# Gathers of the sample blocks: both tables in turns, head by head

### Which function is being tuned?

```python
def _peer(h, wq, subkeys, u_tab, v_tab):          # per block of 128 tokens
    qry = (xb @ wq).reshape(PEER_BLOCK, R_HEADS, 2, HALF_KEY)
    s = jnp.einsum('prsk,snk->prsn', qry, subkeys)
    s1, i1 = lax.top_k(s[:, :, 0], PEER_TOPK)
    s2, i2 = lax.top_k(s[:, :, 1], PEER_TOPK)
    cand_s = s1[..., :, None] + s2[..., None, :]        # 16 x 16 per head
    cand_i = i1[..., :, None] * N_KEYS + i2[..., None, :]
    top_s, top_pos = lax.top_k(cand_s, PEER_TOPK)
    idx = jnp.take_along_axis(cand_i, top_pos, axis=-1)
    gate = jax.nn.softmax(top_s, axis=-1)
    u = jnp.take(u_tab, idx, axis=0)                    # 128 x 8 x 16 x 1024
    act = jax.nn.gelu(jnp.einsum('prkd,pd->prk', u, xb))
    v = jnp.take(v_tab, idx, axis=0)
    return jnp.einsum('prk,prkd->pd', gate * act, v)
```

### What was edited?

The u and v gathers of blocks 1 to 4 become one stream of 33 periods. In period n GpSimd issues the 16 u rows of head n and the 16 v rows of head n-1 in turns. Gelu and coefficients are made per head, the softmax per pair of heads. In a period VectorE takes 16 dots, adds 4 v rows of the head before (those with index 1, 5, 9, 13), makes that head's coefficients after its third dot, and routes the head that comes two periods later; TensorE adds the other 12 v rows. The merge of group B (6 steps ahead, then 3 steps in each of periods 1 to 6), its `w_out` products and its queries are placed between rows of periods 1 to 12. Block 1 has a ring of 8 slots as before, block 2 of 11, blocks 3 and 4 of 23. The sums of odd and even blocks use different PSUM banks, and one accumulator per block on VectorE instead of two. Prompt and mixers are as before.

```diff
-        ST0, ST1, ST2, MROW, U0, U1, U2, U3, XTRA, LOW = range(10)
+        ST0, ST1, ST2, MROW, U0, U1, U2, U3, XTRA, LOW, MIXED, GAP = range(12)
+        SHARED = list(range(12, len(ring)))
         RINGS = {("P", 0): [U3, XTRA, U0, U1, ST0], ("P", 1): [U3, XTRA, ST0, ST1, ST2, U2]}
-        for table in (0, 1):
-            RINGS["A", table] = [ST0, ST1, ST2, MROW, U3, XTRA, U2, LOW]
-            RINGS["B", table] = list(range(len(ring)))
+        RINGS[1] = [ST0, ST1, ST2, MROW, U3, XTRA, U2, LOW]
+        RINGS[2] = RINGS[1] + [GAP, U0, U1]
+        RINGS[3] = RINGS[4] = SHARED + RINGS[2]
+
+        PERIODS = [(e, r) for e in range(1, NB) for r in range(R_HEADS)]
+        STREAM = []
+        for n in range(len(PERIODS) + 1):
+            for i in range(TOPK):
+                if n < len(PERIODS):
+                    STREAM.append((PERIODS[n][0], 0, PERIODS[n][1] * TOPK + i))
+                if n:
+                    STREAM.append((PERIODS[n - 1][0], 1, PERIODS[n - 1][1] * TOPK + i))
         TURN_DOTS = (0, 0, 8, 12)
         LEAD = (4, 5)
         FIRST_DOTS = LEAD[0] + sum(TURN_DOTS)
         slot_of, held_before, times_in = {}, {}, {}
         in_slot, filled, turn_of = {}, [0] * len(ring), {}
...
+        for e, table, j in [(0, table, j) for table in (0, 1) for j in range(SLOTS)] + STREAM:
+            key = ("P", table) if e == 0 else e
+            own = RINGS[key]
+            k = turn_of.get(key, 0)
+            turn_of[key] = k + 1
+            s = own[k % 4 if (e, table) == (0, 0) and j < FIRST_DOTS else k % len(own)]
+            slot_of[e, table, j], held_before[e, table, j] = s, in_slot.get(s)
+            in_slot[s] = (e, table, j)
+            filled[s] += 1
+            times_in[e, table, j] = filled[s]
+
+        DVE_ROWS = {e: [i for i in range(TOPK) if i % 4 == 1] for e in range(1, NB)}
+        PE_ROWS = {e: [i for i in range(TOPK) if i not in DVE_ROWS[e]] for e in range(1, NB)}
...
+        ACC_BANKS = {1: (4, 5), 2: (6, 7), 3: (4, 5), 4: (6, 7)}
+        SCORE_BANKS = {1: (6, 7), 2: (2, 3), 3: (2, 3)}
...
+                def add_pe_row(e, j):
+
+                    pe.wait_ge(diag_ready, added(e, j))
+                    need_row(pe, l, e, 1, j)
+                    for half in (0, 1):
+                        last = mm(ps[ACC_BANKS[e][half]][:, :], diag[(added(e, j) - 1) % DIAGS], row(e, 1, j)[:, 512 * half:512 * half + 512],
+                                  start=(j == PE_ROWS[e][0]), stop=(j == SLOTS - TOPK + PE_ROWS[e][-1]))
+                    last.then_inc(rows_added, 1)
...
+                def head_of_rows(n):
+
+                    e, r = PERIODS[n - 1]
+                    if r == 0:
+                        if e == 2:
+                            w(ex[1].act, ("sc", 3))
+                        elif e > 2:
+                            w(ex[e - 2].dve, ("ffn", 1))
+                    for i in range(TOPK):
+                        if n in range(1, 7) and i in (0, 5, 10):
+                            merge_step("B", 3 * n + 3 + i // 5)
+                        if (n, i) == (7, 10):
+                            merge["B"].join(pe)
+                            mix_product("B", 0, 0)
+                        if n == 8 and i in (5, 10):
+                            mix_product("B", 1, i // 5 - 1)
+                        if (n, i) == (9, 8):
+                            to_features(resid["B"], BLOCKS["B"][0], None, HT["B"][:, 0, :])
+                        if (n, i) == (10, 0):
+                            to_features(resid["B"], BLOCKS["B"][1], BLOCKS["B"][0], HT["B"][:, 1, :])
+                            resid["B"].join(pe)
+                        if n in (10, 11) and i in (4, 8, 12):
+                            query("B", 4 * (n - 10) + i // 4 - 1)
+                        if (n, i) == (12, 8):
+                            peq["B"].join(pe)
+                            next_scores(2, 0)
+                            next_scores(2, 1)
+                        if i in PE_ROWS[e]:
+                            add_pe_row(e, TOPK * r + i)
+                    if n == 7:
+                        mix_product("B", 0, 1)
+                    if n in (10, 11):
+                        query("B", 4 * (n - 10) + 3)
+                    if n == 12:
...
-                ex[1].pe.begin()
+                for st in ex[1:] + [merge["B"], resid["B"], peq["B"]]:
+                    st.pe.begin()
                 next_scores(1, 0)
-                merge["B"].pe.begin()
...
+                for i in range(6):
                     merge_step("B", i)
...
+                for n in range(1, len(PERIODS) + 1):
+                    if n in (4, 6):
+                        next_scores(1, n // 2)
+                    if n == 14:
+                        next_scores(2, 3)
+                    if n in (16, 18, 20, 22):
+                        next_scores(3, (n - 16) // 2)
+                    head_of_rows(n)
...
+                def gelu_head(e, r):
+
+                    act.wait_ge(dot_done, e * SLOTS + TOPK * r + TOPK)
+                    ex[e].act.mark(fn(PK["gel"][:, head_slots(r)], PK["dot"][:, head_slots(r)], ACT.Gelu_apprx_tanh), ("gelu", r))
...
+                def coefficient(e, j):
+
+                    used = added(e, j) - 1 - DIAGS
+                    if used >= 0:
+                        act.wait_ge(rows_added, used + 1)
+                    fn(diag[(added(e, j) - 1) % DIAGS], C["ident"], ACT.Copy, scale=PK["coef"][:, j:j + 1]).then_inc(diag_ready, 1)
...
+                def head_of_coefficients(n):
+
+                    e, r = PERIODS[n - 1]
+                    w(ex[e].dve, ("coef", r))
+                    for i in range(TOPK):
+                        if n in range(1, 7) and i in (5, 10):
+                            gate_step("B", 3 * n + 2 + i // 5)
...
+                        if i in PE_ROWS[e]:
+                            coefficient(e, TOPK * r + i)
+                    if n in range(1, 7):
+                        gate_step("B", 3 * n + 5)
+                    if n == 7:
+                        merge["B"].join(act)
...
+                    if n in (17, 25):
+                        layernorm_act(ex[e - 1], "ln")
...
+                next_scores(1, 0)
+                softmax_pair(1, 0)
+                for i in range(6):
                     gate_step("B", i)
...
+                for n in range(1, len(PERIODS) + 1):
+                    gelu_head(*PERIODS[n - 1])
+                    if n < len(PERIODS) and n % 2 == 0:
+                        softmax_pair(PERIODS[n][0], PERIODS[n][1] // 2)
...
+                    head_of_coefficients(n)
...
                     for step in range(ROUTE_STEPS):
                         route_step(e, r, step)
                         yield
+
+            def pair_gate(e, q, step):
+
+                dk = ex[e].dve
+                fv3 = fvs_of(e)[:, pair_slots(q)].rearrange("p (r k) -> p r k", k=TOPK)
+                g3 = PK["gate"][:, pair_slots(q)].rearrange("p (r k) -> p r k", k=TOPK)
+                gs = PK["gs"][:, 2 * q:2 * q + 2]
+                if step == 0:
+                    dk.mark(tt(g3, fv3, fv3[:, :, 0:1].broadcast_to([P, 2, TOPK]), ALU.subtract), ("tops", q))
+                elif step == 1:
+                    w(ex[e].act, ("gexp", q))
+                    dk.mark(v.tensor_reduce(gs, g3, AX.X, ALU.add), ("gsum", q))
+                else:
+                    w(dk, ("gsum", q))
+                    dk.mark(v.reciprocal(gs, gs), ("grec", q))
+
+            def head_coefs(e, r):
+
+                dk, h = ex[e].dve, head_slots(r)
+                w(dk, ("grec", r // 2))
+                w(ex[e].act, ("gelu", r))
+                dk.mark(stt(PK["coef"][:, h], PK["gel"][:, h], PK["gs"][:, r:r + 1], PK["gate"][:, h], ALU.mult, ALU.mult), ("coef", r))
+
+            def add_dve_row(l, e, j):
+
+                need_row(dve, l, e, 1, j)
+                acc, c = PK["acc"][:, e % 2, :], PK["coef"][:, j:j + 1]
+                if j == DVE_ROWS[e][0]:
+                    w(ex[e].dve, ("coef", 0))
+                    last = ts(acc, row(e, 1, j), c, None, ALU.mult)
+                else:
+                    w(ex[e].dve, ("coef", j // TOPK))
+                    dve.wait_ge(axpy_done, added(e, j) - 1)
+                    last = stt(acc, row(e, 1, j), c, acc, ALU.mult, ALU.add)
+                last.then_inc(axpy_done, 1)
...
+                def head_of_dots(n, aside):
+
+                    e, r = PERIODS[n]
+                    route = iter(())
+                    if n + 2 < len(PERIODS):
+                        route = routing(PERIODS[n + 2][0], PERIODS[n + 2][1], PERIODS[n + 2][1] + 1)
+                    for i in range(TOPK):
+                        dot(l, e, TOPK * r + i)
+                        if r % 2 == 0 and i in (0, 8, 9):
+                            pair_gate(e, r // 2, (0, 8, 9).index(i))
+                        if n and i == 2:
+                            head_coefs(*PERIODS[n - 1])
```

(170 more changed lines are left out.)

173 lines of the change are left out of this document (59 added, 114 removed).

### What does the profiler show before the change?

One profiled execution on the slowest core, in us unless ns is written; L12 is line 12 of the kernel. 1 busy time (PEld: TensorE's weight loads), 2 busy tenths in 40 slices (PEclk: granted clock), 3 DMA queues, 4 the chain that ended last, 5 costly groups with the idle time before them and its releaser, 6 DMA issues.

```text
span 6373.3 us, 56154 instructions
## 1 busy us (share of the span) xinstructions
PE 4533.3 (71%) x18943; PEld 2907.6 (46%) x18943; DVE 4297.5 (67%) x8613; ACT 1383.5 (22%) x2712; POOL 3223.9 (51%) x2860
## 2 busy tenths in 40 slices
PE   5888898988676629073577889989777594644628
PEld 3665865447453324031247748645656442221203
DVE  3236767667797686887533377678778768878672
ACT  4324321420101112010144253215200021111101
POOL 0010134326577777777720101343476776777775
PEclk8989999999888869586789999999888797777859
DMA  4353055539899999999962520554598999999998
GB/s 161 136 212 126 26 166 206 184 121 395 303 356 376 356 348 387 357 388 392 413 255 104 203 92 28 176 205 148 222 362 324 355 393 329 379 383 404 367 399 326
DMA packets 559867, 1731.03 MB, mean 272 GB/s; under 512 B 49114, under 2 KB 61552, under 8 KB 559400
## 3 DMA queue, kind: packets, MB, share of 16 engines
q0 software_dynamic: 368640, 1342.34, 55.5%
q1 hardware_dynamic: 190942, 385.09, 16.7%
HBM read 1713.52 MB, written 16.35 MB: 271 GB/s over the span
## 4 chain that ended last, share of the span: by engine, by line
PE 43%; POOL 18%; DVE 16%; DMA 9%; issue 8%; ACT 4%; SPq 0%; DVEq 0%; ACTq 0%; POOLq 0%
PE ps L1350 17%; POOL arena L2534 7%; PE ps L910 5%; POOL states L2534 5%; POOL slab L2534 3%; DVE arena L1988 3%; PE ps L885 3%; PE ps L919 2%; DMA arena<-in_peer_v,peer_idxs 2%; PE ps L1052 2%; PE ps L1269 2%; DMA states<-in_peer_v,peer_idxs 2%; DMA arena<-in_peer_u,peer_idxs 2%; PE ps L1064 1%; POOL hT L2534 1%
## 5 line engine op out<-in xcount | busy, mean ns | idle before, releaser
L2534 POOL DMA_INDIRECT arena<-in_peer_u,peer_idxs x614 | 743.3, 1211 | 521.9 <-DVE arena L1988 335.2
L1988 DVE CUSTOM_DVE_ANT_0 arena<-arena 128x1024 f32<-128x1024 f32 x614 | 748.2, 1226 | 115.0 <-DMA arena<-in_peer_u,peer_idxs 110.1
L2534 POOL DMA_INDIRECT arena<-in_peer_v,peer_idxs x522 | 569.7, 1091 | 324.6 <-DVE arena L2008 135.0
L1350 PE MATMUL ps<-states,arena 128*128 128x512 f32 x1008 | 459.8, 605 | 222.1 <-ACT arena L1718 211.2
L910 PE MATMUL ps<-hT,slab 128*128 128x512 f32 (+1 forms) x2048 | 590.8, 450 | 23.4 <-DVE arena L2282 11.6
L1350 PE MATMUL ps<-arena 128*128 128x512 f32 x1176 | 523.8, 594 | 7.3 <-DMA arena<-in_peer_v,peer_idxs 6.3
L2534 POOL DMA_INDIRECT states<-in_peer_v,peer_idxs x390 | 446.0, 1144 | 158.3 <-issue 85.2
L1718 ACT ACTIVATE arena<-consts,arena 128x128 f32<-128x128 f32 x768 | 302.4, 401 | 977.2 <-PE ps L1350 973.8
L1350 PE MATMUL ps<-slab,arena 128*128 128x512 f32 x552 | 247.5, 603 | 357.8 <-ACT arena L1718 355.8
L1269 PE MATMUL ps<-hT,slab 128*128 128x256 f32 (+1 forms) x2304 | 463.2, 356 | 21.3 <-DMA slab<-in_w_in 18.3
L2534 POOL DMA_INDIRECT states<-in_peer_u,peer_idxs x306 | 382.0, 1248 | 161.8 <-issue 76.9
(11 more groups left out here) (312 smaller groups left out, 9079.9 us busy)
## 6 DMA issues: line engine op xcount, KB each, us to landing
slab<-in_w_in SPq DMA_DIRECT2D x88, 2048.0 KB, 10.0
slab<-in_ada_w SPq DMA_DIRECT2D x23, 2048.0 KB, 8.0
arena<-in_w_branch SPq DMA_DIRECT2D x36, 1024.0 KB, 19.7
slab<-in_w_out SPq DMA_DIRECT2D x12, 2048.0 KB, 17.1
slab<-in_peer_wq SPq DMA_DIRECT2D x12, 2048.0 KB, 18.8
arena<-mod_scratch SPq DMA_DIRECT2D x30, 512.0 KB, 10.6
arena<-in_peer_u,peer_idxs POOLq DMA_INDIRECT x614, 6.3
arena<-in_peer_v,peer_idxs POOLq DMA_INDIRECT x522, 6.3
```

The lines of the kernel that those rows point to most:

```text
L1350: last = mm(ps[4 + half][:, :], diag[i % DIAGS], row(e, 1, j)[:, 512 * half:512 * half + 512], start=(i == 0), stop=(j == PE_SLOTS[-1]))
L1988: v.tensor_tensor_reduce(out=row(e, 0, j), in0=row(e, 0, j), in1=h_block(e), scale=1.0, scalar=0.0, op0=ALU.mult, op1=ALU.add, accum_out=p ...
L2534: g_.indirect_dma_start(out=row(e, table, j), out_offset=None, in_=(u_rows, v_rows)[table], in_offset=bass.IndirectOffsetOnAxis(ap=PKU["id ...
```

### What were the times without the change?

| what | value |
|---|---|
| median of 3 runs | 6371.46 us (6327.92 to 6379.66) |
| the profiled execution's span | 6373.3 us |
| TensorE busy | 4533.3 us (71%) |
| VectorE busy | 4297.5 us (67%) |
| GpSimd busy | 3223.9 us (51%) |
| DMA queue of the gathers | 368,640 packets, 1342.34 MB, 55.5% of the DMA engines' time |

### What did the forecast say?

It took unevenly spread VectorE and TensorE work to slow the gathers; evened out, 385, 360, 656 and 20 us make 1420 per layer, saving 200 to 230 us with the tail: 6180 us, 8 in 10 between 6080 and 6330.

### What happened to the run time?

The kernel now needs 3.7% more time.

| | before | after |
|---|---|---|
| median | 6371.96 us | 6603.38 us (6598.74 to 6609.6, 4 runs) |
| ratio after / before | | 1.0371, 95% interval 1.0321 to 1.042 |
| span of the profiled execution | 6373.3 us | 6607.2 us |

What follows compares the result with a forecast made beforehand.

Steps and rivals of the forecast that it cites:

- the gain that was forecast for them: Blocks 1 and 2: 385 and 360 us per layer, against some 830 us for both before the change.
- It spreads both engines' work over periods: Sample blocks: per period of 32 gathers, 40.6 us, VectorE needs 35 us and TensorE 21, so the gathers set the pace.
- Block 1 at 48 us a period: Block 1: three TensorE merge steps and 12 rows make 42 us per period and hold back v rows; 385 us in all.
- Block 2 at 45 us a period: Block 2: its periods take 45 us each, 360 us in all.
- In blocks 3 and 4 the DMA queue therefore sets the end: Blocks 3 and 4: 16 periods of 41 us make 656 us, where about 675 were taken.
- The 1.27 us per gather: Sample blocks: pace assumed for the gathers, 40.6 us per period of 32; 1024 per layer would take 1300 us.
- The sum's tail shortens by some 15 us: End of the kernel: the tail of the sum gets some 15 us shorter.
- 1500 to 1535 less 1420 us: Gathers per layer, before less forecast: about 95 to 115 us saved, plus the tail 200 to 230 for both layers.
- The prediction's strongest way to a slower kernel: Blocks 1 and 2: engines wait at every head, 8 and 11 slots don't cover it; 60 us a period, about 6430; slower 0.09.

### Why was the prediction wrong?

The prediction was a gain of about 190 us, to 6180 us; the kernel took 6603 us, 231 us more than before. **The main cause is the ring of slots in block 1 and at its change to block 2.** In the stream of two tables a row's slot is held longer than eight slots can cover. With one slot more in block 1, and its four rows per head that VectorE sums added one dot sooner, and no work taken from any engine, the ratio to the kernel before fell from 1.0371 to 1.0086, 77% of the loss. Blocks 1 and 2 then took 812 and 827 us in the two layers, down from 909 and 906, where the kernel before took 820 and 816. Over both layers period 8 (the last v rows of block 1 beside the first u rows of block 2) gave back about 91 us of this and periods 1 to 7 (the rest of block 1) about 81. So the loss in these blocks is gone, but the gain that was forecast for them (745 us a layer) did not come. Most of the rest lies in blocks 3 and 4, where gathers wait for dots on VectorE.

- **"It spreads both engines' work over periods": right as a count, and not what sets the pace.** Of a period (16 u rows of one head and 16 v rows of the head before) VectorE was to need 35 us and TensorE 21; in blocks 3 and 4 VectorE is busy about 58 of 80 us, TensorE about 50 of 80 at a clock of 0.83 (1.00 is 2.4 GHz), so neither of the two fills a period. In blocks 1 and 2 waits for slots fill it, in blocks 3 and 4 GpSimd's issuing of the gathers.
- **"Block 1 at 48 us a period": mis-sized, and for the wrong reason.** It measured 59. The reason given was TensorE's merge steps between the rows; with most of these products left out the periods stayed at 58.5 us. What held them in the first place is a loop through one slot: the four v rows per head that VectorE sums all fall into the same slot of eight, and each is added only after the dot of a u row asked for three gathers later. The slot was held 14.3 us, and four turns are 57 us. Adding these rows one dot sooner cut GpSimd's wait for that slot from 69 to 19 us in the first layer and the period to 54 and 55 us; with a ninth slot as well it was 53 and 54. So the ring accounts for 5 to 7 of the 11 us by which block 1 was above the later periods of block 2.
- **"Block 2 at 45 us a period": near for seven of its eight periods, which took 47.7 us, and missed for the first.** That one took 106.5 us, since two rings with slots in common were started at the same slot, so that each of the first eight v rows waited for the dot of the u row issued just ahead of it. The sum had no term for this. Starting the second ring five slots further on brought it to 70 us and the kernel from 6603 to 6542 us. The diff showed both rings and the order of the stream; following sixteen entries would have shown it.
- **"In blocks 3 and 4 the DMA queue therefore sets the end", 41 us a period: mis-sized, 46 us, and the limit is another.** GpSimd's issuing sets it: 512 gathers of 1.11 us with 0.30 us between them are 722 of 733 us. The 1.27 us per gather came from stretches in which VectorE either did nothing but dots, in step with the gathers, or little at all. In the mixed stream a gather often begins under a dot and then ends 0.81 us after the dot does; alone it takes 0.94 us. In the second layer the mean of a gather in these blocks rose from 1.04 to 1.11 us (533.99 and 568.67 us for 512), 35 of the 43 us that the layer lost here. With dots over half of the columns in these blocks a gather took 0.99 us, the period 42 us, and 512 gathers 670 us where the kernel before took 690: the DMA engines come near the forecast pace, 1.31 us per gather against 1.27, as soon as GpSimd issues at that pace.
- **"The sum's tail shortens by some 15 us": it didn't.** From the end of the last gather to the end of the kernel it is 39.5 us before (6333.8 to 6373.3) and 37.0 us after (6570.2 to 6607.2).
- **The sum has slips of its own.** 1500 to 1535 less 1420 us is 80 to 115 a layer, not 95 to 115. And the gathers of blocks 3 and 4, put at 675 us a layer before, took 693 and 690.
- **The other side was named, and its price mis-added.** The prediction's strongest way to a slower kernel was that 8 and 11 slots can't cover the chain through all engines, with 60 us a period in blocks 1 and 2 and 6430 us. For block 1 that is what happened; "slower" got a chance of 0.09. By the prediction's own terms 60 us a period make 960 + 656 + 20 = 1636 us a layer, 101 to 136 more than the 1500 to 1535 it started from, so about 6570 to 6640 us and not 6430. The two layers' gathers took 1636 and 1640 us; that they meet this sum is partly luck, since blocks 3 and 4 were slower than in it, block 2's later periods faster, and period 8 is not in it.

What stays open: with nine slots and the sooner rows block 1 still takes 53 to 54 us per period where blocks 2 to 4 take 46 to 48. In block 1 a u row lands 7.6 to 7.8 us after its issue in that kernel, in the others 6.2 to 6.4, while weights are loaded on the same DMA engines. These loads, with some tiles of activations, are 23 of the 156 MB that the DMA engines move in 419 us there in the first layer (372 GB/s); at that rate this is, as an estimate, 62 us or some 8 us per period, a term that the prediction left out and that is of the size of the rest. Whether this is the cause was not tried.

### What carries over to other kernels?

- Before two streams share a ring, write out a few dozen entries with the slot of each and the distance to its next use, and do so at every change of ring; compare that distance, in gathers, with issue to landing plus the wait for the consumer in program order. A distance of 1 costs a whole round trip each time, and a ring whose length is a multiple of the stream's pattern ties one kind of row to one slot.
- Overlap that is added up from busy times holds only if the buffers cover the longest holding time. Here a slot of block 1 was held 9 us on average by a u row, 11 by a v row of TensorE and 14 by one of VectorE, and eight slots at 1.27 us per gather give 10.
- A rate read in a stretch where two engines happen to run in step is not the rate of a mixed stretch. And a DMA share of 1.00 need not mean that the DMA engines are the limit: it was 1.00 at 391 GB/s in blocks 3 and 4 before, and 403 GB/s went through once GpSimd's gathers were shorter. Add up the issuing engine's own time per transfer first.

### What did the runs show of the hardware?

A gather issued by GpSimd (0.94 us of its time) that begins while VectorE has a dot of two SBUF operands (1.23 us) under way mostly waits for the dot and ends 0.81 us after it: 728 of the 750 gathers that began in the kernel after under a dot with more than 0.13 us to go, 326 us over the 0.94 us each. The other 22 began within 0.04 us of the dot's start and did not wait. The Trainium skill states in "SBUF — State Buffer", section "Who interferes with whom", that a VectorE instruction with two SBUF inputs contends with a GpSimd instruction that reads SBUF. In its section "Summary: rules for kernel authors" it states that the second one to issue blocks fully until the first finishes. For a gather behind a dot the trace agrees: the waits are whole remainders of a dot, up to 1.05 us, and not a share of it, and halving the dot brought the mean gather from 1.11 to 0.99 us. For a dot behind a gather it does not: the 956 dots of the kernel after that began during a gather took 1.22 us in the median, as the others did.

Two tables read in turns by 4 KB rows cost the DMA engines nothing that these runs show: 403 GB/s in the stretch with half dots, against 391 GB/s in the same blocks before, where each table was read by itself.
